# Queries projected right behind the keys, and each chunk's gated conv moved one stage later beside its own attention

### Which function is being tuned?

```python
h = rmsnorm(x, norm1_g) * (1 + sc1) + sh1
q, k, v, fg, xin, bg, cg = jnp.split(h @ w_in, IN_SPLITS, axis=-1)   # 3 x 512, 8, 3 x 512 columns
q = rmsnorm(q per head, q_norm_g); k = rmsnorm(k per head, k_norm_g) # 8 heads of 64
F = cumsum(log_sigmoid(fg + b_forget))
attn = causal softmax(q.k / 8 + F[t] - F[s]) @ v
conv = bg * causal_dwconv(cg * xin, conv_mix_w)                      # 3 taps
x = x + g1 * (concat(attn, conv) @ w_out)
h2 = rmsnorm(x, norm2_g) * (1 + sc2) + sh2
u_gate, u_val = split(causal_dwconv(h2 @ w_up, ffn_conv_w))          # 2 x 2816
out = x + g2 * ((silu(u_gate) * u_val) @ w_down)
```

### What does the change do?

The projection of a chunk is split in two. `keyed_units` holds v, fg, keys and, right behind them, queries; `conv_units` holds the twelve conv groups. The first chunk's keyed units run alone; then the conv of chunk tc and the keyed units of chunk tc+1 are merged with the attention of chunk tc; the last chunk's conv goes ahead of the output tiles that are merged with the last attention. The small units (`na`, `nb`, `mod`, `g1`, `fold`, `ev`, `x5`) get new places in the list. `QC`, the copies of keys and queries, gets four slots for two, at 8 KB more of the arena, for which the reserved scratch of the DMA descriptors is set to 8192 bytes. The load of the query weights is issued ahead of the conv weights. Waits that stood for "this chunk's projection is over" now look at the conv's counter.

```diff
-def projection_units(tc, extra):
-    main = [group(("v", 4 * tc + t4)) for t4 in range(4)] + [group(("fg", tc))] if tc else [[]] * 5
+def keyed_units(tc):
+    main = [group(("v", 4 * tc + t4)) for t4 in range(4)] + [group(("fg", tc))] if tc else []
     main += [group(("qk", tc, 4))]
     main += [group(("qk", tc, n)) + [("fin", tc, n - 1)] for n in (5, 6, 7)]
+    main += [group(("qk", tc, 0)) + [("fin", tc, 7)]]
+    main += [group(("qk", tc, n)) + [("fin", tc, n - 1)] for n in (1, 2, 3)]
+    return main
+
+def conv_units(tc):
+    main = []
     for j in range(4):
-        main.append(group(("cx", tc, j)) + ([("fin", tc, 7)] if j == 0 else []) + group(("cc", tc, j)) + group(("cb", tc, j)))
-    main += [group(("qk", tc, 0))]
-    main += [group(("qk", tc, n)) + [("fin", tc, n - 1)] for n in (1, 2, 3)]
-    if tc:
-        main[0] = main[0] + [("fin", tc - 1, 3)]
+        main += [group(("cx", tc, j)) + ([("fin", tc, 3)] if j == 0 else []), group(("cc", tc, j)), group(("cb", tc, j))]
+    return main
...
-    order = []
-    for tc in range(4):
+    order = spread(keyed_units(0), {0: [("na", 4)], 1: [("nb", 4), ("na", 5)], 4: [("nb", 5), ("na", 6)]})
+    for tc in range(3):
...
-        proj = projection_units(tc, extra)
-        order += merge(proj, attention_units(tc - 1), 1.1) if tc else proj
+        if tc == 0:
+            at(2, ("nb", 6), ("na", 7))
+            at(6, ("nb", 7))
+        else:
+            at(7, ("ev", 4 * tc + 7))
+        if tc < 2:
+            for k, n in enumerate((13, 16, 19, 22)):
+                at(n, ("na", 4 * (tc + 2) + k))
+            for k, n in enumerate((11, 13, 15, 17, 19, 21, 23, 24) if tc == 0 else (1, 3, 5, 8, 10, 12, 15, 18)):
+                at(n, ("mod", 8 * tc + k))
+        else:
+            at(1, ("g1", 0))
+            at(2, ("g1", 1))
+            for k, n in enumerate((12, 13, 15, 16, 18, 19, 21, 23)):
+                at(n, ("fold", k))
+        order += merge(spread(conv_units(tc) + keyed_units(tc + 1), extra), attention_units(tc), 1.1)
...
-    outs += group(("oa", 0)) + [("fin", 3, 3)] + group(("o", 0)) + [("x5", 1)] + out_tile(1)
+    outs += spread(conv_units(3), {0: [("x5", 1)], 11: [("x5", 0)]}) + out_tile(0) + out_tile(1)
...
-    order += [("x5", 0)] + merge(outs, attention_units(3), 1.0)
+    order += merge(outs, attention_units(3), 1.0)
...
-        QC = [view(O_QC + i * 2048, [128, 512], F32) for i in range(2)]
+        QC = [view((O_QC, O_QC + 2048, O_MORE, O_MORE + 2048)[i], [128, 512], F32) for i in range(4)]
...
-                    if k > 10:
-                        sem, val = fin_read(k - 2)
+                    if k > 12:
+                        sem, val = fin_read(k - 4)
                         dve.wait_ge(s[sem], val)
-                    dve.tensor_copy(out=QC[k % 2], in_=bank(BANK[("qk",) + u[1:]])).then_inc(s["v_qc"], 1)
+                    dve.tensor_copy(out=QC[k % 4], in_=bank(BANK[("qk",) + u[1:]])).then_inc(s["v_qc"], 1)
...
             pool.dma_start(out=WK, in_=Dm["w_k"]).then_inc(s["d_wk"], 16)
+            pool.dma_start(out=WQ, in_=Dm["w_q"]).then_inc(s["d_wq"], 16)
             for j in range(4):
                 pool.dma_start(out=WC[j], in_=Dm["w_c"][j]).then_inc(s["d_wc%d" % j], 16)
-            pool.dma_start(out=WQ, in_=Dm["w_q"]).then_inc(s["d_wq"], 16)
```

More of the change, by code:

```diff
@@ L17 @@
 EPS = 1e-6
-ARENA_BYTES = 212736
+ARENA_BYTES = 220928
 SEMS = [
@@ L95, in group, with spread @@
     return [("h", u), u]
-def projection_units(tc, extra):
-    main = [group(("v", 4 * tc + t4)) for t4 in range(4)] + [group(("fg", tc))] if tc else [[]] * 5
+def keyed_units(tc):
+    main = [group(("v", 4 * tc + t4)) for t4 in range(4)] + [group(("fg", tc))] if tc else []
     main += [group(("qk", tc, 4))]
     main += [group(("qk", tc, n)) + [("fin", tc, n - 1)] for n in (5, 6, 7)]
-    for j in range(4):
-        main.append(group(("cx", tc, j)) + ([("fin", tc, 7)] if j == 0 else []) + group(("cc", tc, j)) + group(("cb", tc, j)))
-    main += [group(("qk", tc, 0))]
-    main += [group(("qk", tc, n)) + [("fin", tc, n - 1)] for n in (1, 2, 3)]
-    if tc:
-        main[0] = main[0] + [("fin", tc - 1, 3)]
+    main += [group(("qk", tc, 0)) + [("fin", tc, 7)]]
[3 more added lines that the diff above has]
+    main = []
+    for j in range(4):
+        main += [group(("cx", tc, j)) + ([("fin", tc, 3)] if j == 0 else []), group(("cc", tc, j)), group(("cb", tc, j))]
+    return main
+def spread(main, extra):
     out = []
@@ L132, in tensor_order, with at @@
 def tensor_order():
-    order = []
-    for tc in range(4):
+    order = spread(keyed_units(0), {0: [("na", 4)], 1: [("nb", 4), ("na", 5)], 4: [("nb", 5), ("na", 6)]})
+    for tc in range(3):
         extra = {}
+        def at(n, *us):
+            extra.setdefault(n, []).extend(us)
         if tc == 0:
[L138 to L154, removed]
-        proj = projection_units(tc, extra)
-        order += merge(proj, attention_units(tc - 1), 1.1) if tc else proj
+            at(2, ("nb", 6), ("na", 7))
[13 more added lines that the diff above has]
+        order += merge(spread(conv_units(tc) + keyed_units(tc + 1), extra), attention_units(tc), 1.1)
     outs = []
@@ L414, in build_nc @@
 def build_nc():
-    nc = bass.Bass("TRN2", target_bir_lowering=False)
+    nc = bass.Bass("TRN2", target_bir_lowering=False, dynamic_dma_scratch_size=8192)
     Dm = {}
@@ L451, in build_nc @@
         O_WIN, O_HT, O_KPAD, O_VP, O_QPAD, O_MIX = 0, 51328, 67712, 100480, 125056, 133248
+        O_MORE = 212736
         O_PT, O_X, O_XN, O_QC, O_RS, O_SQ, O_XS, O_Z, O_AV, O_FE, O_FF, O_HI, O_FT, O_RD, O_SMALL = (
@@ L772, in scalar_program @@
                         act.wait_ge(s["v_qc"], k - 8)
-                        act.activation(out=SQ[k % 2], in_=QC[k % 2], func=AF.Square).then_inc(s["a_sq"], 1)
+                        act.activation(out=SQ[k % 2], in_=QC[k % 4], func=AF.Square).then_inc(s["a_sq"], 1)
                     else:
@@ L831, in scalar_program @@
                         act.wait_ge(s["pe_qk"], 32)
+                        act.wait_ge(s["pe_cb"], 16)
                     if n >= 4:
@@ L966, in vector_program @@
                     dve.wait_ge(s["a_rs"], k)
-                    src = QC[k % 2] if tc else bank(BANK["qk", tc, n])
+                    src = QC[k % 4] if tc else bank(BANK["qk", tc, n])
                     if tc:
@@ L1139, in gpsimd_program @@
                                 pool.wait_ge(s["p_cv"], before(u, "cm"))
-                        pool.tensor_tensor(out=KPAD[rows, h, tc * 512:(tc + 1) * 512], in0=QC[k % 2][rows, :],
+                        pool.tensor_tensor(out=KPAD[rows, h, tc * 512:(tc + 1) * 512], in0=QC[k % 4][rows, :],
                                            in1=RS[k % 2][rows, :], op=ALU.mult).then_inc(s["p_k"], 1)
@@ L1156, in gpsimd_program @@
                     if kc == 0:
-                        pool.wait_ge(s["pe_qk"], 24)
+                        pool.wait_ge(s["pe_cb"], 12)
                     if kc == 4:
@@ L1233, in sync_program @@
                     if t < 16:
-                        sp.wait_ge(s["pe_qk"], 8 * (t // 4 - 1))
+                        sp.wait_ge(s["pe_cb"], 4 * (t // 4 - 1))
                         dst = HT[t // 4 % 2][:, :, t % 4 * 128:(t % 4 + 1) * 128]
                     else:
-                        sp.wait_ge(s["pe_qk"], 32)
+                        sp.wait_ge(s["pe_cb"], 16)
                         dst = H2T[:, :, (t - 16) * 128:(t - 15) * 128]
```

### What does the profiler show before the change?

One profiled execution on the slowest core, in us unless ns is written; L12 is line 12 of the kernel. 1 busy time (PEld: TensorE's weight loads), 2 busy tenths in 40 slices (PEclk: granted clock), 3 DMA queues, 4 the chain that ended last, 5 costly groups with the idle time before them and its releaser, 6 DMA issues.

```text
span 960.1 us, 14730 instructions; the slowest of 8 cores (954.2 to 960.1 us)
## 1 busy us (share of the span) xinstructions
PE 863.3 (90%) x4448; PEld 400.2 (42%) x4448; DVE 545.3 (57%) x737; ACT 462.4 (48%) x674; POOL 182.4 (19%) x218
## 2 busy tenths in 40 slices
PE   0579779788988997999899999999999999999998
PEld 0334334343443443444344444444444444444443
DVE  4577545753563434234357888884266877778322
ACT  2253556586767776788624454543113444334000
POOL 3001032114104530000003233230002232331000
PEclk9999979999999999999999999999999999999999
DMA  8997463273202202955549878661785334331232
GB/s 169 184 199 173 80 118 78 47 142 55 37 21 60 74 33 60 226 141 156 170 109 209 149 120 132 109 115 44 201 214 133 68 72 81 66 67 23 88 131 88
DMA packets 54651, 106.63 MB, mean 111 GB/s; under 512 B 28592, under 2 KB 29872, under 8 KB 54192
## 3 DMA queue, kind: packets, MB, share of 16 engines
q0 software_dynamic: 13968, 47.73, 29.9%
q1 hardware_dynamic: 40608, 57.96, 21.1%
HBM read 129.29 MB, written 16.78 MB: 152 GB/s over the span
## 4 chain that ended last, share of the span: by engine, by line
PE 70%; DVE 8%; issue 8%; DMA 6%; ACT 5%; POOL 1%; ACTq 0%; DVEq 0%; SPq 0%; POOLq 0%
PE ps L698 23%; PE ps L577 19%; PE ps L715 16%; PE ps L664 5%; PE ps L681 4%; DMA arena<-w_ada 4%; DVE arena L1064 3%; DMA arena<-x 2%; DVE arena L1067 2%; ACT arena L808 2%; ACT arena L742 1%; DVE arena L962 1%; PE ps L668 1%; ACT arena L820 1%; DVE arena L911 0%
## 5 line engine op out<-in xcount | busy, mean ns | idle before, releaser
L698 PE MATMUL ps<-arena 128*128 128x512 bf16 x1408 | 307.3, 380 | 5.2 <-DVE arena L911 2.8
L577 PE MATMUL ps<-arena 128*128 128x512 bf16 x1016 | 260.4, 390 | 23.7 <-DVE arena L962 16.3
L698 PEld LDWEIGHTS ps<-arena 128*128 128x128 bf16 x1408 | 137.8, 98 | 173.2 <-issue 9.7
L808 ACT ACTIVATE arena<-ps 128x1024 bf16<-128x1024 f32 (+2 forms) x160 | 140.0, 894 | 51.0 <-PE ps L668 26.9
L577 PEld LDWEIGHTS ps<-arena 128*128 128x128 bf16 x1016 | 96.7, 100 | 141.9 <-issue 45.5
L715 PE MATMUL ps<-arena 128*128 128x512 bf16 x704 | 152.3, 379 | 0.8 <-DVE arena L1067 0.8
L1064 DVE SCALAR_TENSOR_TENSOR arena<-ps,arena 128x1023 f32<-128x1023 f32 x88 | 112.5, 1279 | 65.0 <-POOL arena L1178 32.5
L1067 DVE SCALAR_TENSOR_TENSOR arena<-ps,arena 128x1022 f32<-128x1022 f32 x88 | 112.7, 1281 | 9.5 <-DVE arena L1064 0.5
L837 ACT ACTIVATE arena<-ps,arena 128x1024 f32<-128x1024 f32 x88 | 96.1, 1107 | 39.7 <-PE ps L698 39.6
L715 PEld LDWEIGHTS ps<-arena 128*128 128x128 bf16 x704 | 68.8, 98 | 84.2 <-issue 1.3
L664 PE MATMUL ps<-arena 128*128 128x512 bf16 (+1 forms) x320 | 90.5, 354 | 8.7 <-ACT arena L808 8.4
(11 more groups left out here) (93 smaller groups left out, 650.6 us busy)
## 6 DMA issues: line engine op xcount, KB each, us to landing
arena<-w_up POOLq DMA_DIRECT2D x44, 512.0 KB, 6.6
arena<-x SPq DMA_DIRECT2D x32, 512.0 KB, 5.3
arena<-w_ada POOLq DMA_DIRECT2D x24, 512.0 KB, 7.8
arena<-x1d SPq DMA_DIRECT2D x24, 512.0 KB, 5.4
x1d<-arena SPq DMA_DIRECT2D x16, 512.0 KB, 2.9
out<-arena SPq DMA_DIRECT2D x16, 512.0 KB, 3.2
arena<-w_down POOLq DMA_DIRECT2D x22, 256.0 KB, 7.9
arena<-w_out SPq DMA_DIRECT2D x8, 512.0 KB, 3.7
```

Of the source, the lines that this page charges most:

```text
L577: ins = pe.matmul(bank(BANK[u]), lhs, rhs, start=kc == 0, stop=kc == 7)
L698: ins = pe.matmul(P[:, t2 * 512:(t2 + 1) * 512], UPAN[idx % 3][:, kc, gv * 128:(gv + 1) * 128], H2T[:, kc, hf * 1024 + t2 * 512:hf * 1024 ...
L808: act.activation(out=PT[i % 3][:, 0:width], in_=bank(BANK["s", i], 2)[:, 0:width], func=AF.Exp).then_inc(s["a_p"], 1)
```

### What were the times without the change?

| | before |
|---|---|
| device time, median of 3 runs | 963.23 us |
| profiled execution: span of the slowest core | 960.1 us (the eight cores: 954.2 to 960.1) |
| TensorE busy (PE) | 863.3 us, 90% |
| VectorE busy (DVE) | 545.3 us, 57% |
| ScalarE busy (ACT) | 462.4 us, 48% |
| GpSimd busy (POOL) | 182.4 us, 19% |
| mean granted TensorE clock of the profiled core | 0.983 |

### What was expected?

Between 60 and 465 us TensorE sets the pace with unchanged work, so only its waits can change: 963.2 - 14 - 3 + 5 + 2 = 953 us, with 8 chances in 10 between 943 and 966.

### Faster or slower?

The kernel now needs 1.7% more time.

| | before | changed |
|---|---|---|
| device time, median | 963.06 us (4 runs) | 980.64 us (4 runs) |
| ratio to before | 1 | 1.0174 (95%: 1.0157 to 1.0191) |
| profiled execution: own time, span of the slowest core | -, 960.1 us | 980.39 us, 978.6 us |
| spans of the eight cores | 954.2 to 960.1 us | 973.8 to 978.6 us |
| mean granted TensorE clock, by core | 0.978 to 0.989 | 0.961 to 0.970 |

The change makes the kernel slower by 1.74%, about 16.8 us.

The account below looks back on a forecast made before the run.

Parts of the forecast that it names:

- the bare start: First chunk's attention: keys and queries without conv between, first scores wait for normalized queries; about 5 us of new idle time.
- the collisions: Unspecified collisions of the new order of work, anywhere in the stretch; 2 us lost.
- The four slots save 14 us: Key and query copies at L962: less standing behind GpSimd's key multiplies saves 14 of TensorE's 24 us of waits.
- late exponentials: With four copy slots, the wait moves to ScalarE's two-slot reciprocal root; part of it returns there, no separate size.
- More filler for the last attention: Last attention: 12 moved conv groups fill TensorE's waits for exponentials (8.4 us over the whole stretch), saving about 3 us.
- The strongest way to the other side: Eight back-to-back key and query groups queue at ScalarE's two slots; 24 us of waits return at L664; 968 us.
- a low clock in the bare start: Part of the 968 us case: the TensorE clock falls, as it did to 0.82, in the first attention's new start.

### Why was the prediction wrong?

The measured outcome is the sum of two parts that pull against each other, both measured by runs that have one without the other. Four slots in the old order took 954.0 us, a ratio of 0.9894, so the slots save 10.2 us. The new order with its four slots took 980.6 us, a ratio of 1.0174, so the order costs 27.0 us. Together that is 16.8 us slower, where 10 us faster was forecast. The earlier load of the query weights and the new waits on the conv's counter are in every run of the new order and were not timed alone.

**The main cause is the new order, and the largest single piece of it that a run shows is the bare start of the first attention.** With the first chunk's conv moved out of the way, the first scores come to TensorE at 79.5 us instead of 99.7, and there they wait 9.1 us for two small copies that lay the forget sums beside the keys. These take 15.4 and 17.5 us from issue to landing while the weights load, where the median of the eight such copies is 2.7 us; the old order had the same slow copies (15.9 and 18.3 us) and hid them behind the conv. After the wait TensorE starts at the lower of its two clocks, 1.2 GHz: the first 128x512 matmul takes 0.59 us against 0.38 of the last single one before the wait, and the granted clock is 0.50 of full from 88.5 to 93 us. TensorE is busy 4.01 us of that stretch, so about 2 us are lost to the clock, an estimate from half speed. With six of the twelve conv groups put ahead of the first scores, nothing else changed, the copies were as slow (14.8 and 17.2 us), nobody waited for them, the clock was 1.00 from 75 to 105 us, where it was 0.79 and then 0.87, and the kernel took 966.9 us, a ratio of 1.0042. So 12.7 of the 27.0 us (10.4 to 15.0 with both intervals) go with this start.

The Trainium skill, "DMA: Bandwidth & Descriptors", section "Issuing engines are not separate DMA queues", says that DMAs started by the scalar, sync or gpsimd engine run on the same 16 DMA engines and interleave. The trace agrees: the copies come from SyncE and the weights from GpSimd, and the copies land when the weights are nearly done (17.5 us against 2.7; DMA share 0.99 until 88.5 us and 0.02 from 91). That the weights are what slows the copies is read from this coincidence in three kernels; no run moved the weights.

The Trainium skill, "TensorE: Matmul & The Clock Gate", section "HAM oscillation — how this bites in real kernels", describes bursts of matmuls that start at the low clock again after each wait for a DMA. The trace agrees: 0.59 us for the first matmul after the wait.

Two steps of the forecast failed, and the larger miss is the collisions. The forecast's sum was 14 and 3 us saved against 5 and 2 us lost. In the same terms the runs and the trace give 10.2 and 5.2 us saved against 12.7 and 19.5 us lost. It also took it that only the waits of the trace before could change; the 9.1 us wait is none of them.

Step by step:

- *The four slots save 14 us of the 24 us in which TensorE waits for the copies.* Right in mechanism; 10.2 us in the old order (5.7 to 14.8, so 14 is not excluded; the wait falls from 24.0 to 14.9 us), 12.9 us in the new one (992.0 us with two slots, 980.6 with four). That part of the wait would come back as late exponentials was not seen: the scores waited 9.2 us for them with the slots alone, 8.4 before, and 1.8 in the changed kernel. The query multiplies' longer wait for the reciprocal roots, 32.4 us, comes with the order: it is 26.7 with two slots in the new order, and 9.9 with four in the old one, 10.3 before.
- *More filler for the last attention saves 3 us.* Right, and too small by the trace: TensorE is idle 4.0 us of that stage instead of 9.2, and the wait of the scores for the exponentials falls from 8.4 us over all stages to 1.8.
- *The bare start costs 5 us, since the first scores wait for the normalized queries.* This step failed, in its wait and its size. The price came from four VectorE instructions per query group. The queries of the first scores were ready at about 79.6 us, as good as in time. The wait that ended last was another one of the same scores, for the forget rows: 12.7 us with the clock. Its condition stands in the code beside the one for the queries (`d_kf`), and the landing of the copies at 86 to 87 us could be read from the trace before, where nothing waited for it.
- *Collisions of the new order cost 2 us.* This step failed too, and by more: it was a guess with no row behind it. Without the start the order still costs 14.3 us, and that is after the gain of 5.2 us in the last stage, so the collisions, as the remainder of the sum, come to about 19.5 us. 5.8 us of them are the places of the norms of the next chunk's tiles, half of which lay among keys and queries: with the norms ahead of the keys, on top of the six conv groups, the ratio fell from 1.0042 to 0.9982.
- *The strongest way to the other side was that keys and queries back to back pass the two slots of the reciprocal root in order, and the waits return as late exponentials.* As a direction it was right, as a cause not: with the five value and forget groups set between keys and queries the kernel took 979.7 us, ratio 1.0168, no different from the change, and the wait for the exponentials fell. What it said of a low clock in the bare start did come, but from the wait for the DMA.

The rest of the collisions, 13.7 us, is open; 8.5 us of it (about 4 to 13 with both intervals) stay as a net loss of the new order, its conv groups first and its norms early, against four slots in the old order. In the traces of these two, TensorE waits 5.3 us more for the weight panels of the modulation matmuls (1.9 to 6.8 us on the eight cores) and 4.1 us more for the copies, 19.0 against 14.9; neither wait was taken away alone. In the last merged stage of the changed kernel GpSimd folds the output weights between the key multiplies and is busy 16.98 of 26 us from 353 to 379 us, with TensorE busy 15.13. The folds alone do not explain it: in the kernel before, they lay between key multiplies as well, with GpSimd busy 19.30 of 28 us from 304 to 332 us and TensorE 24.28. Emptying the stretch of modulation matmuls was tried together with the norms; the matmuls then waited 12.1 us for their panels, so their own share is not known either.

### What carries over to other kernels?

Before work that fills a stretch is moved away, list every semaphore that the next instruction behind it waits for, and look up in the trace when each arrives, those too that nobody waits for now: a slow small copy costs nothing until the work in front of it is gone. A term for collisions that no row of the trace stands behind is where a forecast of a new order is weakest: here 2 us became 19.5. A change that bundles a new buffer with a new order should be timed in halves: here the buffer alone gave 954.0 us, and the order took all of it back and 16.8 us more. Count a wait of a helping engine as saved only as far as the engine that sets the pace waits less: in the new order the two more slots took 37.1 us of waiting for GpSimd from VectorE's copies (44.9 to 7.8), and TensorE's waits for the copies and the time both fell by 12.9 us.

### What did the runs show of the hardware?

Two copies of 128 KB each, issued while the weights loaded (DMA share 0.92 to 1.03 from 60 to 90 us), took 14.8 to 18.3 us to land in the kernel before, the changed one and the one with the conv groups first, against a median of 2.6 to 2.7 us over all eight. TensorE stood idle from 79.5 us; its granted clock was 0.98 up to 84 us, 0.50 from 84 to 88.5, and still 0.50 from 88.5 to 93 while it worked. Putting conv groups in front of the 9.1 us wait gave 12.7 us; the low clock behind the wait accounts for an estimated 2 us of the rest, and what is left is within the interval.
